# Moving the squares of 24 output-row norms from VectorE to ScalarE in a hybrid encoder layer

### What is the reference?

```python
h = rmsnorm(x, mix_norm_g)                       # x (4, 4096, 1024) f32
q, k, v, g_attn, cb, cc, ch, g_conv = split(h @ w_in)
o_attn = rmsnorm(diff_attention(q1, q2, k1, k2, v, lam), subln_g) * (1 - lambda_init) * silu(g_attn)
o_conv = cb * depthwise_conv3(cc * ch, conv_w) * silu(g_conv)
x = x + concat([o_attn, o_conv]) @ w_out
gate = sigmoid(rmsnorm(x, ple_norm_g) @ w_ple_gate)      # norm "3"
x = x + gate * (p @ w_ple_proj)
return rmsnorm(x, final_norm_g)                          # norm "4"
# rmsnorm(x, g) = x * rsqrt(mean(x*x) + eps) * g
```

### Which lines change?

The squares of norm 3 (`sq3`) and norm 4 (`sq4`) of tiles 0 to 11 become ACT activations with the function Square and an accumulated sum. Each is planned one round after the step that gives its input, and `x1n` and `out` one round later than before. The squares no longer count in the round's length.

```diff
-          "g_raw": 0.65, ..., "sq3": 1.2, "sq4": 1.2, "mix_a": 0.7, ...}
+          "g_raw": 0.65, ..., "mix_a": 0.7, ...}
...
         if half and t < 12:
-            p.later(0, ("sq3", t), ("eps3", t), ("rstd3", t))
-            p.later(1, ("x1n", t), ("x1_t", t), lambda: p.later(2, lambda: ended.add(("x1_t", t))))
+            p.later(1, ("sq3", t), ("eps3", t), ("rstd3", t))
+            p.later(2, ("x1n", t), ("x1_t", t), lambda: p.later(2, lambda: ended.add(("x1_t", t))))
...
             p.later(0, ("x2", t))
-            p.later(0 if t < 12 else 1, ("sq4" if t < 12 else "sq4_last", t), ("eps4", t), ("rstd4", t))
+            p.later(1, ("sq4" if t < 12 else "sq4_last", t), ("eps4", t), ("rstd4", t))
             if t < 8:
                 p.later(0, ("load_x2", t + 4))
-            p.later(1 if t < 12 else 5, ("out", t), ("store", t))
+            p.later(2 if t < 12 else 5, ("out", t), ("store", t))
...
-        elif kind == "sq3":                      # vector_program
-            t = key
-            dve.wait_ge(*done("x1", (t, 1)))
-            if t >= 2:
-                dve.wait_ge(*ld.turned1(t - 2))
-            dve.scalar_tensor_tensor(out=m.X1N[turn_slot(t)], in0=m.X[out_slot(t)], scalar=1.0 / 1024.0, in1=m.X[out_slot(t)], op0=ALU.mult,
-                                     op1=ALU.mult, accum_out=m.ss3[:, t:t + 1]).then_inc(sem["sq3"], 1)
...
-        elif kind == "sq4":
-            t = key
-            dve.wait_ge(*done("x2", t))
-            dve.scalar_tensor_tensor(out=m.X[out_slot(t)].bitcast(BF16)[:, 0:D], in0=m.GP[t % NGP], scalar=1.0 / 1024.0, in1=m.GP[t % NGP],
-                                     op0=ALU.mult, op1=ALU.mult, accum_out=m.ss4[:, t:t + 1]).then_inc(sem["sq4"], 1)
...
-        elif kind == "sq4_last":                 # scalar_program
+        elif kind == "sq3":
+            t = key
+            act.wait_ge(*done("x1", (t, 1)))
+            if t >= 2:
+                act.wait_ge(*ld.turned1(t - 2))
+            act.activation(out=m.X1N[turn_slot(t)], in_=m.X[out_slot(t)], func=AF.Square, scale=1.0 / 32.0,
+                           accum_out=m.ss3[:, t:t + 1]).then_inc(sem["sq3"], 1)
+
+        elif kind in ("sq4", "sq4_last"):
             t = key
             act.wait_ge(*done("x2", t))
             act.activation(out=m.X[out_slot(t)].bitcast(BF16)[:, 0:D], in_=m.GP[t % NGP], func=AF.Square, scale=1.0 / 32.0,
-                           accum_out=m.ss4[:, t:t + 1]).then_inc(sem["sq4_last"], 1)
+                           accum_out=m.ss4[:, t:t + 1]).then_inc(sem[kind], 1)
```

More of the change, by code:

```diff
@@ L110 @@
           "x2": 1.3, "out": 1.3, "halo_cols": 0.1, "bias": 0.3, "evac": 0.5, "va": 0.65, "c_raw": 0.65, "u": 0.65,
-          "g_raw": 0.65, "gate_raw": 0.65, "g_mul": 0.8, "gb": 0.65, "gate_mul": 0.8, "sq3": 1.2, "sq4": 1.2, "mix_a": 0.7, "x1": 0.65, "gated": 0.65, "norm_max": 0.65, "halo_raw": 0.2}
+          "g_raw": 0.65, "gate_raw": 0.65, "g_mul": 0.8, "gb": 0.65, "gate_mul": 0.8, "mix_a": 0.7, "x1": 0.65, "gated": 0.65, "norm_max": 0.65, "halo_raw": 0.2}
 class Plan:
```

### What did one profiled run look like?

The page is one execution under the profiler, slowest core; times in us unless marked ns, Lnnn a source line. Parts: engine busy times, 40 slices in busy tenths (PEclk is TensorE's granted clock), DMA queues, the critical chain, the costliest instruction groups (busy, mean ns, idle before and its releaser), DMA issues.

```text
span 861.3 us, 18039 instructions; the slowest of 8 cores (855.3 to 861.3 us)
## 1 busy us (share of the span) xinstructions
PE 773.6 (90%) x6216; PEld 420.7 (49%) x6216; DVE 445.7 (52%) x728; ACT 520.8 (60%) x629; POOL 241.4 (28%) x336
## 2 busy tenths in 40 slices
PE   1999989999999899999989997998989999989893
PEld 0544435575555455555544554554545545544341
DVE  3853434521337554456468566245544455435777
ACT  3344348876557577577455566876767677766133
POOL 2566542222000332220234453031401322050021
PEclk9999999999999899999999999999999999999998
DMA  9950345312600200220000272401211122141032
GB/s 226 276 165 1 80 130 137 81 43 37 117 20 2 50 2 1 99 50 2 1 2 1 51 123 68 93 15 62 63 68 44 25 81 81 62 124 38 25 74 122
DMA packets 46839, 58.97 MB, mean 68 GB/s; under 512 B 35488, under 2 KB 35616, under 8 KB 45472
## 3 DMA queue, kind: packets, MB, share of 16 engines
q1 hardware_dynamic: 43872, 43.66, 17.1%
q0 software_dynamic: 2880, 14.16, 9.4%
HBM read 55.19 MB, written 8.39 MB: 74 GB/s over the span
## 4 chain that ended last, share of the span: by engine, by line
PE 64%; DVE 13%; issue 9%; DMA 5%; POOL 4%; ACT 4%; DVEq 0%; ACTq 0%; POOLq 0%; SPq 0%
PE psR L854 22%; PE psA L990 15%; PE psS L961 9%; PE psS L854 5%; PE psR L859 4%; PE psR L1048 3%; ACT ZONE L1467 2%; DMA SGA<-x 2%; DVE ZONE L1213 2%; DMA WB<-w_in 2%; DVE HT L1385 1%; DVE HT L1391 1%; PE psR L1058 1%; PE psS L957 1%; POOL r L1634 1%
## 5 line engine op out<-in xcount | busy, mean ns | idle before, releaser
L1467 ACT ACTIVATE ZONE<-psS,bias 128x1024 bf16<-128x1024 f32 (+3 forms) x340 | 326.9, 1007 | 135.3 <-PE psS L961 111.7
L990 PE MATMUL psA<-VA,ZONE 128*128 128x129 bf16 x3034 | 221.2, 222 | 10.2 <-DVE ZONE L1224 4.5
L990 PEld LDWEIGHTS psA<-VA,ZONE 128*128 128x128 bf16 x3034 | 193.3, 99 | 68.3 <-issue 24.7
L961 PE MATMUL psS<-QT,KT 64*128 64x512 bf16 (+3 forms) x858 | 134.1, 361 | 9.3 <-ACT ZONE L1467 7.0
L854 PE MATMUL psR<-HT,WB 128*128 128x512 bf16 x536 | 128.0, 382 | 3.8 <-DVE SGA L1288 3.0
L854 PEld LDWEIGHTS psR<-HT,WB 128*128 128x128 bf16 x536 | 47.6, 98 | 74.0 <-issue 26.8
L1467 ACT ACTIVATE ZONE<-psS,bias_own 128x1024 bf16<-128x1024 f32 (+3 forms) x69 | 65.6, 999 | 21.8 <-PE psS L961 15.7
L961 PEld LDWEIGHTS psS<-QT,KT 64*128 64x128 bf16 x858 | 33.3, 94 | 60.9 <-issue 39.7
L1627 POOL TENSOR_SCALAR v<-ss 128x1 f32<-128x1 f32 x32 | 7.1, 222 | 194.3 <-DVE QT L1367 79.7
L1565 POOL TENSOR_SCALAR c<-rs,neglam 128x4 f32<-128x4 f32 x15 | 6.7, 449 | 190.0 <-DVE rs L1241 190.0
L1559 POOL TENSOR_TENSOR MIXC<-KT 128x512 bf16<-128x512 bf16 x32 | 35.2, 1102 | 55.5 <-ACT KT L1436 55.3
(11 more groups left out here) (204 smaller groups left out, 1040.3 us busy)
## 6 DMA issues: line engine op xcount, KB each, us to landing
ZONE<-x SPq DMA_DIRECT2D x24, 512.0 KB, 5.1
y<-HT SPq DMA_DIRECT2D x16, 512.0 KB, 2.6
WB<-w_in POOLq DMA_DIRECT2D x6, 1024.0 KB, 10.5
SGA<-x SPq DMA_DIRECT2D x8, 512.0 KB, 16.4
KT<-x SPq DMA_DIRECT2D x8, 512.0 KB, 4.2
VA<-x SPq DMA_DIRECT2D x8, 512.0 KB, 5.3
HT<-w_g POOLq DMA_DIRECT2D x1, 2048.0 KB, 14.3
ZONE<-w_in POOLq DMA_DIRECT2D x1, 1024.0 KB, 9.7
```

The source lines that it names most:

```text
L961: ins = pe.matmul(m.psS[b][:, j * 512 + s0 * 128:j * 512 + s1 * 128], lhsT=m.KT[64 * j:64 * j + 64, h, kt * 128:(kt + 1) * 128], rhs=m.QT[ ...
L990: ins = pe.matmul(m.psA[bk][:, col * 129:col * 129 + 129], lhsT=m.ET[e][:, j * 512 + sb * 128:j * 512 + (sb + 1) * 128], rhs=m.VA[:, t["h" ...
L1467: act.activation(out=dst.rearrange("p (j q) -> p j q", j=2)[:, :, s0:s1], in_=scores, func=AF.Exp, bias=bias, scale=1.0).then_inc(sem["exp ...
```

### How long did it take before?

| | us |
|---|---|
| median of 3 runs | 864.43 |
| lowest, highest | 860.99, 912.56 |
| the profiled execution | 862.29 |
| its span on the slowest core | 861.3 |
| PE busy | 773.6 (90%) |
| DVE busy | 445.7 (52%) |
| ACT busy | 520.8 (60%) |
| GpSimd busy | 241.4 (28%) |

### Faster or slower?

Change in run time: -1.2%.

| | before | after |
|---|---|---|
| median, us | 862.80 | 852.92 |
| lowest, us | 860.99 | 849.91 |
| ratio of after to before | | 0.9881, 95% interval 0.9847 to 0.9915 |
| span of the profiled execution, slowest core | 861.3 | 848.8 |
| DVE busy, us | 445.7 | 414.6 |

The first median is taken over one run more than the 864.43 us above. The kernel became 1.2% faster. The forecast was 862 us with a range down to 853 us, so the time fell just outside, and the gain was four times the forecast one.

A forecast was written before the change was run, and what follows sets the result against it. TensorE was taken to bound the middle and DVE the end; 864.4 us, +1 for the middle (about +6 for ACT's squares, 5 off for DVE) and -3.5 for the end gave about 862 us, range 853 to 870 us.

The forecast's parts named there:

- TensorE sets the pace in the middle, and a late DVE holds it up through the one bank: Output rows of tiles 0 to 9, 540 to 800 us: TensorE bounds; late DVE delays it, 4.2 us behind the gated product.
- DVE gives back 5 us there: Middle, during attention: fewer bank waits and shorter waits for GpSimd's rstd take 5 us off.
- ACT's squares cost TensorE 0.3 us each, 6 us: Middle: some 22 squares on ACT delay the next exps, 0.3 us of TensorE each on average, about +6 us.
- The end shortens by 3.5 us, tiles 10 and 11 taking the step of those whose squares ACT does already: Behind attention, DVE sets the pace: out spacing falls from 6.31 to 4.31 us for two tiles, -4 us, counted as -3.5.
- The strongest way to slower: ACT stands before a square until DVE has `x2`, and the exps behind it stand too: Attention rounds: 12 stops of 1 us more give 874 us; slower by over 2% had chance 0.04.

### Why the forecast missed

The measured gain is 1.2% (ratio 0.9881, 0.9847 to 0.9915), 862.8 to 852.92 us; forecast were 862 us and 0.3%, in a range from 853 to 870 us. The main cause of the gain is the plan, not the engine: the squares, `x1n` and `out` one round later, with the squares left on DVE, gave a ratio of 0.9886 (0.9865 to 0.9907). The move to ACT without the later plan made the kernel 1.75% slower (1.0146 to 1.0203). In the middle, from the first output row to the end of attention, the kernel took 257.8 us before and 248.8 us after; behind it 54.9 and 53.3 us.

The mechanism. While attention lasts, one PSUM bank carries all of TensorE's products but the scores and those with V, and mostly it is DVE that empties it, in its own order. Before, a square (1.22 us), a stand for rstd (the norm's factor, which GpSimd makes from the square; about 1.2 us) and a scaling (1.28 us, `x1n` or `out`) often lay together, 3.7 us, in front of a step that empties a bank, in a round of some 3 us. One such block made a ready bank of the turns wait 1.47 us; another, in front of the step that empties the banks of the products with V, held TensorE up for 2.51 us. The later plan puts the scaling behind the emptying step, and rstd comes meanwhile: DVE's waits for rstd fell from 26.9 to 5.2 us and TensorE's for DVE from 15.1 to 5.7 us. It is the block that counts: taking 1.1 us of square out of it gave a ratio of 0.9867, taking out only the stand for rstd 0.9891, and putting the scalings alone later 0.9879. These do not add up, because they shorten the same block: with the shorter squares TensorE stood 7.1 us for DVE, with the whole later plan 7.0 us, with the later plan and the squares off DVE 5.7 us. Nor are they worth the same: without the stands TensorE still stood 11.1 us, and 9.6 us with the scalings alone later, as in some places `x2` and a square, without a stand, lie in front of the emptying step. In one of these TensorE stood 1.21 us in both of those runs and 0.50 us with the shorter squares. How the whole difference comes about was not followed up.

The steps of the forecast, one by one:

- *TensorE sets the pace in the middle, and a late DVE holds it up through the one bank.* Right for the most part: 10.7 of the 15.1 us were for the turns' bank, 4.4 us for the banks of the products with V. The Trainium skill, "Perfetto Trace Analysis", section "Optimization Strategies", says to work on those engines that block the critical path when the matmul engine idles for others. This trace agrees: DVE was half idle, and still TensorE waited 15.1 us for it against 5.3 us for ACT.
- *DVE gives back 5 us there.* This is the step that failed. With most of the cost on ACT taken out (moved squares over 8 of 1024 columns) the middle fell from 257.8 to 245.6 us, so the term was 12.2 us (10.2 us on the cores whose clock did not fall, see below). The forecast read only the largest single row, 4.2 us of wait behind the gated product; all nine rows of TensorE waiting for DVE add up to 15.1 us from 540 to 800 us. It also named the shrinking wait for rstd only in passing, without pricing the 26.9 us of it.
- *ACT's squares cost TensorE 0.3 us each, 6 us.* Right in kind, too large: 248.8 us against 245.6 us with the squares shortened, 3.2 us over about 22 squares, or 0.15 us each (1.9 us on cores whose clock did not fall). TensorE's waits for ACT rose from 5.3 to 7.6 us. ACT had more room than the forecast read: 42.8 us of idle stood before the exps of full width alone, 69.7 us before all exps from 540 to 800 us. That a square behind both exps of a round falls mostly into this gap is argued from these figures.
- *The end shortens by 3.5 us, tiles 10 and 11 taking the step of those whose squares ACT does already.* It shortened by 1.6 us. Their `out` steps are 5.61 us apart, not the 4.31 us of the tiles with squares on ACT before: DVE stands 1.80 us for rstd before each, as `out` comes one turn after its square there, and four for the later tiles. The sum had taken over the step of tiles whose plan these two did not get.
- *The strongest way to slower: ACT stands before a square until DVE has `x2`, and the exps behind it stand too.* In the kernel after, ACT's waits for DVE in the middle are 1.6 us in all. With the squares on ACT in their old rounds they are 21.9 us, and TensorE's waits for ACT 24.9 us; this is what the round in between guards against.

The Trainium skill, the same page, section "Matmul Optimizations", asks that all eight PSUM banks be used. Here all eight are in use while attention lasts, four for the scores, three for the products with V and one for the turns; through the last one came 10.7 of the 15.1 us. Whether a second bank for the turns, taken from the others, would pay was not tried.

Of TensorE's clock: in the middle the granted clock fell to 1.2 GHz, half of full speed, for stretches of 3.4 us (one of 6.8 us): one or two on seven of the eight cores before, one on six cores after. On the slowest core before, TensorE had stood 2.51 us for DVE until 629.2 us, and the clock fell at 631.2 us; on another core the same stand of 2.50 us was followed by no fall, so what made the clock fall stays open. The cores without such a stretch took 255.8 us for the middle before (one core) and 247.5 to 247.6 us after (two cores), so 8.2 of the 9.0 us came without it; those with one stretch took 1.0 to 1.4 us longer than those with none, in both kernels. By such cores alone the later plan with the squares on DVE took 247.4 us, the shorter squares on DVE 247.3 us, and the kernel after with its squares shortened 245.6 us.

### What carries over to other kernels?

Look at what stands in an in-order queue in front of the step that frees a shared buffer, its waits included; moving a step that waits for another engine behind the freeing step can give as much as taking work off the engine (ratio 0.9886 against 0.9867 here), and loads no other engine. When work does move to an engine with the critical exps in its queue, plan it a round after its input is made. Sum all rows of the bounding engine's waits for an engine before pricing its relief, not the largest alone.

### What did the runs show of the hardware?

DVE's square with two inputs in SBUF is not always 1.22 us. The kernel before, timeline, DVE and GpSimd together:

```profile
574.14 1.04 POOL L1573 TENSOR_TENSOR ZONE<-ZONE,rs 128x512 f32<-128x512 f32 x1 [0.21 <-POOL c L1565]
574.25 2.01 DVE L1367 SCALAR_TENSOR_TENSOR QT<-VA 128x1024 bf16<-128x1024 f32 x1 [0.18 <-DVE VA L1353]
...
575.14 2.02 POOL L1577 TENSOR_TENSOR ZONE<-ZONE,c 128x512 f32<-128x512 f32 x1
```

The square took 2.01 us. Two GpSimd products overlapped it: the one that had begun before it took its usual 1.04 us, the one that began during it 2.02 us. All 12 squares of norm 3 on ACT took 1.05 to 1.06 us, also the one at 575.93 us, which ran beside two such GpSimd steps. That DVE and GpSimd shared something is argued from these rows, not isolated. The Trainium skill, "SBUF — State Buffer", section "Who interferes with whom", says that a DVE instruction with two SBUF inputs contends with a GpSimd instruction that reads SBUF, and that ACT never waits on anyone; these rows agree.

The accumulated sum costs another instruction on either engine: 0.08 us on DVE, 0.20 us on ACT. It overlaps the end of the square, so a square of 1024 columns with its sum takes about 1.23 us from start to end on DVE and 1.15 us on ACT. Over the whole kernel DVE's busy time fell by 31.1 us and ACT's rose by 22.5 us.
